# The last down projection of set b in two parts of its tokens, and the old states' copy in eight pieces in the second pass

**Profiler page.** One profiled execution on the slowest core, in us unless ns is written; L12 is line 12 of the kernel. 1 busy time (PEld: TensorE's weight loads), 2 busy tenths in 40 slices (PEclk: granted clock), 3 DMA queues, 4 the chain that ended last, 5 costly groups with the idle time before them and its releaser, 6 DMA issues.

```text
span 1848.6 us, 41240 instructions; the slowest of 8 cores (1823.8 to 1848.6 us)
## 1 busy us (share of the span) xinstructions
PE 1761.0 (95%) x14480; PEld 1135.0 (61%) x14480; DVE 897.2 (49%) x2129; ACT 926.5 (50%) x1801; POOL 230.2 (12%) x433
## 2 busy tenths in 40 slices
PE   6999989989899999999989999999999998999996
PEld 3665556655567776677756666666656665556663
DVE  3221757787452152156886541152127688754214
ACT  3322637777552351357887731252126788773112
POOL 2010111100121111111200001010110210000101
PEclk9999978879999999999989999999999998999998
DMA  9996888755999999679985657386565996542642
GB/s 186 181 152 106 148 123 137 128 93 92 166 175 172 167 198 163 108 124 156 163 151 92 135 86 127 63 141 133 94 101 94 158 160 107 92 82 45 115 80 77
DMA packets 69255, 234.56 MB, mean 127 GB/s; under 512 B 8352, under 2 KB 13088, under 8 KB 68256
## 3 DMA queue, kind: packets, MB, share of 16 engines
q0 software_dynamic: 60688, 211.38, 70.8%
q1 hardware_dynamic: 8368, 20.54, 3.6%
HBM read 428.16 MB, written 13.38 MB: 239 GB/s over the span
## 4 chain that ended last, share of the span: by engine, by line
PE 84%; DVE 5%; issue 4%; ACT 3%; DMA 3%; POOL 0%; DVEq 0%; ACTq 0%; POOLq 0%
PE ps L444 53%; PE ps L497 17%; PE ps L601 4%; PE ps L558 3%; PE ps L465 1%; PE ps L545 1%; DMA ring<-taps 1%; PE ps L453 1%; DMA ring<-wgu 1%; DMA TX_b<-x_in 1%; PE ps L534 1%; DVE yg_a L1074 1%; PE ps L575 1%; PE ps L642 1%; PE ps L589 1%
## 5 line engine op out<-in xcount | busy, mean ns | idle before, releaser
L444 PE MATMUL ps<-yg_a,ring 128*128 128x384 bf16 x2976 | 522.2, 329 | 2.6 <-DMA ring<-wgu 2.2
L444 PE MATMUL ps<-yg_b,ring 128*128 128x384 bf16 (+1 forms) x2976 | 470.3, 312 | 0.4 <-ACT TX_a L868 0.4
L444 PEld LDWEIGHTS ps<-yg_a,ring 128*128 128x128 bf16 x2976 | 290.9, 98 | 193.4 <-issue 5.7
L444 PEld LDWEIGHTS ps<-yg_b,ring 128*128 128x128 bf16 x2976 | 292.3, 99 | 149.5 <-issue 2.5
L1088 DVE TENSOR_TENSOR big_b<-Cp_b,ps 128x384 bf16<-128x384 f32 (+1 forms) x132 | 66.1, 507 | 242.3 <-PE ps L444 153.2
L1088 DVE TENSOR_TENSOR big_a<-Cp_a,ps 128x384 bf16<-128x384 f32 x132 | 71.8, 551 | 225.2 <-PE ps L444 189.4
L497 PE MATMUL ps<-big_a,ring 128*128 128x384 bf16 x1056 | 179.6, 326 | 0.0
L834 ACT ACTIVATE Cp_a<-ps 128x384 f32<-128x384 f32 x132 | 63.8, 489 | 225.9 <-PE ps L444 203.6
L198 ACT ACT_TABLE_LOAD x135 | 173.2, 1283 | 3.5 <-PEq L248 1.1
L834 ACT ACTIVATE Cp_b<-ps 128x384 f32<-128x384 f32 (+1 forms) x132 | 58.9, 454 | 206.2 <-PE ps L444 181.4
L497 PE MATMUL ps<-big_b,ring 128*128 128x384 bf16 (+1 forms) x1056 | 159.0, 308 | 0.0
(11 more groups left out here) (283 smaller groups left out, 2370.8 us busy)
## 6 DMA issues: line engine op xcount, KB each, us to landing
ring<-wgu POOLq DMA_DIRECT2D x132, 512.0 KB, 10.3
ring<-wd POOLq DMA_DIRECT2D x66, 512.0 KB, 7.5
ring<-win POOLq DMA_DIRECT2D x48, 512.0 KB, 9.1
ring<-taps POOLq DMA_DIRECT2D x48, 512.0 KB, 12.7
ring<-wout POOLq DMA_DIRECT2D x24, 512.0 KB, 10.2
ring<-kTs POOLq DMA_DIRECT2D x16, 512.0 KB, 11.0
ring<-vs POOLq DMA_DIRECT2D x16, 512.0 KB, 10.8
ring<-taps POOLq DMA_DIRECT2D x24, 256.0 KB, 8.5
```

The costliest lines, as they stand in the source:

```text
L444: ins = pe.matmul(out, l, m, start=(k == 0), stop=(k == n - 1))
```

**Old kernel.**

| what | value |
|---|---|
| profiled execution, time / span of core 1 | 1850.16 us / 1848.6 us |
| spans of the cores | 1823.8 to 1848.6 us |
| mean granted TensorE clock, core 1 / core 3 | 0.967 / 0.982 |
| TensorE / VectorE / ScalarE / GpSimd busy | 95% / 49% / 50% / 12% |
| copy of the old states: issued at, issue to landing | 199.4 us, 20.0 us |
| DMA share at 185 to 199 / 199 to 210 / 210 to 220 / 1170 to 1250 us | 0.57 / 1.25 / 0.77 / 0.66 |
| granted clock at 210 to 220 / 220 to 235 / 235 to 260 us | 1.00 / 0.98 / 0.78 |
| last two operations of VectorE begin at | 1843.49, 1843.96 us |
| y_out<-x_b, four stores at the end, issue to landing | 3.0 us |

**Computes.**

```python
def swiglu(x, w_gate, w_up, w_down):
    return (jax.nn.silu(x @ w_gate) * (x @ w_up)) @ w_down

def decoder_layer(x, conv4_buf, lru_h0, conv31_buf, mem_k, mem_v, p):
    x = x + FFN_RES * rmsnorm(swiglu(rmsnorm(x, p['g_ff1_pre']), p['ff1_w_gate'], p['ff1_w_up'], p['ff1_w_down']), p['g_ff1_post'])
    mix, new_conv4, new_h, new_conv31 = token_mixer(rmsnorm(x, p['g_mix_pre']), conv4_buf, lru_h0, conv31_buf, p)
    x = x + rmsnorm(mix, p['g_mix_post'])
    x = x + rmsnorm(memory_attention(rmsnorm(x, p['g_mem_pre']), mem_k, mem_v, p['w_q'], p['w_o']), p['g_mem_post'])
    x = x + FFN_RES * rmsnorm(swiglu(rmsnorm(x, p['g_ff2_pre']), p['ff2_w_gate'], p['ff2_w_up'], p['ff2_w_down']), p['g_ff2_post'])
    return x, new_conv4, new_h, new_conv31
```

**Change tried.** The down projection of set b in the last pass runs first for tokens 0 to 255 and then for tokens 256 to 383, all 8 output chunks each time, with the same 11 weight slabs held in the ring for both. Square, sum, norm and residual follow for each part by itself, VectorE does all chunks of both, and the result goes to the tile TX, where each part is contiguous, and from there in four stores per part. GpSimd has no arithmetic left there. The copy of the old states is issued in eight pieces of 176 KB, each after two more of set a's 22 up projections in the last ffn of the second pass. The strings of turns and of PSUM banks follow from this; of them only SyncE's is shown. The host puts y_out's last block together from its two parts.

```diff
     "sync": turns(
-        "m3b8abab2ab2a5b2ab3"),
+        "m3b8abab2am5bmamb2mabababa2b5"),
 }

 PROMPT = {"a": [384, 384, 384], "b": [256, 256, 384]}
 S_IN, S_OUT = 0, 1
+PARTS = ((0, 256), (256, 384))
...
@@ -221,6 +222,11 @@
             found[sid, si] = at, n
             at += 8 * n
     return found
+
+
+def in_parts(sid, si, tag):
+
+    return (sid, si, tag) == ("b", PASSES - 1, "f1")


 X_BLOCK, Y_BLOCK = blocks("f0", n_in), blocks("f1", n_out)
...
@@ -373,7 +379,6 @@
         pe_norm, pe_ffn, pe_mix, pe_att, pe_mem = [sem("pe_" + s) for s in ("norm", "ffn", "mix", "att", "mem")]
         act_norm, act_ffn, act_mix, act_att, act_mem, act_const = [sem("act_" + s) for s in ("norm", "ffn", "mix", "att", "mem", "const")]
         dve_norm, dve_ffn, dve_mix, dve_att, dve_mem, dve_const = [sem("dve_" + s) for s in ("norm", "ffn", "mix", "att", "mem", "const")]
-        pool_norm = sem("pool_norm")
         slab_in = [sem("slab_in%d" % i, 16) for i in range(NRING)]
         in_vecs, in_phased, in_zs, in_h0, in_wlru, in_sel, in_back, in_mem = [
             sem("in_" + s, 16) for s in ("vecs", "phased", "zs", "h0", "wlru", "sel", "back", "mem")]
...
@@ -416,6 +421,11 @@
         def in_tokens(ap):
             return ap.rearrange("p (q j) -> p j q", q=4)

+        def last_out(part, c0, c1=None):
+
+            lo, hi = PARTS[part]
+            return flat(HB.TX[:])[:, 8 * lo + c0 * (hi - lo):8 * lo + (c1 or c0 + 1) * (hi - lo)]
+
         def x_from(tag, g):
             return g.TX if tag == "f0" else g.x

...
@@ -452,6 +462,28 @@
                     pe.wait_ge(*act_norm("sq", si, tag, g.sid, d))
                     ins = pe.matmul(ps[g.stat][:, :n], ones[:, :], g.hT[:, d, :n], start=(d == 0), stop=(d == 7))
                 ins.then_inc(*pe_norm.up("sum", si, tag, g.sid))
+
+            def parts_down(si, tag, g):
+                sid = g.sid
+                for part, (lo, hi) in enumerate(PARTS):
+                    for d in range(8):
+                        yield
+                        wd = {i: slab(si, tag, "wd", i) for i in wd_slabs(d)}
+                        if part == 0 and d == 0:
+                            pe.wait_ge(*dve_ffn("mul", si, tag, sid, NFC - 1))
+                        b = bank(("y", part, d), act_norm, "yg", si, tag, sid, part, d)
+                        for half in range(2):
+                            if half:
+                                yield
+                            for k in range(11 * half, 11 * half + 11):
+                                i = 22 * d + k
+                                ins = pe.matmul(b[:, lo:hi], wd[i // 16][:, (i % 16) * 128:(i % 16 + 1) * 128], g.big[:, k, lo:hi], start=(k == 0), stop=(k == NFC - 1))
+                        ins.then_inc(*pe_norm.up("y", si, tag, sid, part, d))
+                        if part:
+                            slabs.done(pe, [(si, tag, "wd", i) for i in wd_slabs(d)], pe_norm, "y", si, tag, sid, part, d)
+                    yield
+                    pe.wait_ge(*dve_norm("yadd", si, tag, sid, part, 7))
+                    pe.matmul(ps[g.stat][:, lo:hi], ones[:, :], g.xcb[:, lo:hi], start=True, stop=True).then_inc(*pe_norm.up("ysum", si, tag, sid, part))

             def postsum(si, tag, g):
                 n = n_out(g.sid, si, tag)
...
@@ -480,6 +512,9 @@
                     b = bank(("up", si, tag, sid, j), dve_ffn, "mul", si, tag, sid, j)
                     h_group(si, tag, g, b[:, :n], sv[:, 1], n, False).then_inc(*pe_ffn.up("up", si, tag, sid, j))
                     slabs.done(pe, [(si, tag, "gu", j)], pe_ffn, "up", si, tag, sid, j)
+                if in_parts(sid, si, tag):
+                    yield from parts_down(si, tag, g)
+                    return
                 for d in range(8):
                     yield
                     wd = {i: slab(si, tag, "wd", i) for i in wd_slabs(d)}
...
@@ -821,6 +856,27 @@
                 act.wait_ge(*pe_norm("ysum", si, tag, sid))
                 yield from rstd_of("yrstd", si, tag, g, ps[g.stat][:, :n], n, 1.0 / D)

+            def parts_post(si, tag, g, gain):
+                sid = g.sid
+                for part, (lo, hi) in enumerate(PARTS):
+                    for d in range(8):
+                        yield
+                        act.wait_ge(*pe_norm("y", si, tag, sid, part, d))
+                        src = ps[bank_of["y", part, d]][:, lo:hi]
+                        if d >= 3:
+                            act.wait_ge(*dve_norm("yadd", si, tag, sid, part, d - 2))
+                        act.activation(out=g.ysq[d][:, lo:hi], in_=src, func=AF.Square).then_inc(*act_norm.up("ysq", si, tag, sid, part, d))
+                        act.activation(out=g.yg[:, d, lo:hi], in_=src, func=AF.Copy, scale=gain(d)).then_inc(*act_norm.up("yg", si, tag, sid, part, d))
+                    yield
+                    tables(LOGEXP)
+                    act.wait_ge(*pe_norm("ysum", si, tag, sid, part))
+                    act.activation(out=g.sd[:, lo:hi], in_=ps[g.stat][:, lo:hi], func=AF.Ln, bias=epsb[:, :], scale=1.0 / D).then_inc(
+                        *act_norm.up("yrstd_ln", si, tag, sid, part))
+                    yield
+                    tables(LOGEXP)
+                    act.wait_ge(*act_norm("yrstd_ln", si, tag, sid, part))
+                    act.activation(out=g.rstd[:, lo:hi], in_=g.sd[:, lo:hi], func=AF.Exp, scale=-0.5).then_inc(*act_norm.up("yrstd", si, tag, sid, part))
+
             def ffn(si, tag, g):
                 sid = g.sid
                 n = n_in(sid, si, tag)
...
@@ -834,6 +890,9 @@
                     act.activation(out=g.Cp[j % 2][:, :n], in_=ps[bank_of["gate", si, tag, sid, j]][:, :n], func=AF.Silu).then_inc(
                         *act_ffn.up("silu", si, tag, sid, j))
                 li = 0 if tag == "f0" else 1
+                if in_parts(sid, si, tag):
+                    yield from parts_post(si, tag, g, lambda d: vh[:, li, d:d + 1])
+                    return
                 yield from post(si, tag, g, "dn", lambda d: vh[:, li, d:d + 1])

             def mix_front(si, g, c):
...
@@ -1057,10 +1116,9 @@
                         dve.wait_ge(*dve_norm("yadd", si, tag, sid, d - 1))
                     dve.tensor_tensor(out=(g.csum if d < 7 else g.xcb)[:, :n], in0=g.csum[:, :n], in1=g.ysq[d][:, :n], op=ALU.add).then_inc(
                         *dve_norm.up("yadd", si, tag, sid, d))
-                top = 6 if (si, tag, sid) == (PASSES - 1, "f1", "b") else 8
-                for d in range(top + 1):
-                    yield
-                    if d == top:
+                for d in range(9):
+                    yield
+                    if d == 8:
                         dve.wait_ge(*dve_norm("ygr", si, tag, sid, d - 1))
                         dve.tensor_tensor(out=g.x[:, d - 1, :n], in0=xb[:, d - 1, :n], in1=g.yg[:, d - 1, :n], op=ALU.add).then_inc(
                             *dve_norm.up("x", si, tag, sid, d - 1))
...
@@ -1077,6 +1135,28 @@
                         dve.tensor_tensor(out=g.x[:, d - 1, :n], in0=xb[:, d - 1, :n], in1=g.yg[:, d - 1, :n], op=ALU.add).then_inc(
                             *dve_norm.up("x", si, tag, sid, d - 1))

+            def parts_add(si, tag, g):
+                sid = g.sid
+                for part, (lo, hi) in enumerate(PARTS):
+                    for d in range(1, 8):
+                        yield
+                        dve.wait_ge(*act_norm("ysq", si, tag, sid, part, d))
+                        if d > 1:
+                            dve.wait_ge(*dve_norm("yadd", si, tag, sid, part, d - 1))
+                        dve.tensor_tensor(out=(g.csum if d < 7 else g.xcb)[:, lo:hi], in0=g.csum[:, lo:hi], in1=g.ysq[d][:, lo:hi], op=ALU.add).then_inc(
+                            *dve_norm.up("yadd", si, tag, sid, part, d))
+                    for d in range(9):
+                        yield
+                        if d == 0:
+                            dve.wait_ge(*act_norm("yrstd", si, tag, sid, part))
+                        if d < 8:
+                            dve.tensor_tensor(out=g.yg[:, d, lo:hi], in0=g.yg[:, d, lo:hi], in1=g.rstd[:, lo:hi], op=ALU.mult).then_inc(
+                                *dve_norm.up("ygr", si, tag, sid, part, d))
+                        if d:
+                            dve.wait_ge(*dve_norm("ygr", si, tag, sid, part, d - 1))
+                            dve.tensor_tensor(out=last_out(part, d - 1), in0=g.x[:, d - 1, lo:hi], in1=g.yg[:, d - 1, lo:hi], op=ALU.add).then_inc(
+                                *dve_norm.up("x", si, tag, sid, part, d - 1))
+
             def ffn(si, tag, g):
                 sid = g.sid
                 n = n_in(sid, si, tag)
...
@@ -1087,7 +1167,7 @@
                     dve.wait_ge(*pe_ffn("up", si, tag, sid, j))
                     dve.tensor_tensor(out=g.big[:, j, :n], in0=g.Cp[j % 2][:, :n], in1=ps[bank_of["up", si, tag, sid, j]][:, :n], op=ALU.mult).then_inc(
```

(54 more changed lines are left out.)

**Estimate beforehand.** Time was set by back-to-back matmuls then a serial chain at the end, and by TensorE's standstill for a slab around 220 us. 1841.4 - 3.9 - 5 gave about 1832.5 us, range 1823 to 1840.

**Outcome.** Faster: a run takes 1.0% less time than it did.

The changed kernel takes 1821.93 us (median, 1821.25 to 1823.22 in 4 runs) and the kernel before 1840.11 us (1840.07 to 1841.38 in 3 runs); the ratio is 0.990, with a 95% interval of 0.988 to 0.9919. Medians, means and ratios in this document leave out the executions in which the cores of a die ran at a lower granted clock and took longer, as those of 1973.43 us beside these three of the kernel before and, later, of 1869.21 us with two cores at a mean clock of 0.963 and 0.965. Since the time is that of the slowest of eight cores, I also use the mean span of the eight: 1832.7 us before (7 runs, made later, beside the first four experiments) and 1815.2 us after (4 runs), 17.5 us less.

What follows compares the result with a forecast made beforehand.

Steps and rivals of the forecast that it cites:

- 3.9 us gained at the end: After the last matmuls: 10.0 us in place of 16.25, less TensorE's added cost; net gain about 3.9 us.
- 5 by moving the copy: Around 220 us: without the copy's 1408 KB the taps slab arrives earlier by most of TensorE's 6.4 us wait.
- most of the wait: 5 us: Moving the copy brings the taps slab earlier by 5 us of the 6.4 us that TensorE waits for it.
- a few us either way: The clock, 0.78 after the wait, could move the time a few us up or down.
- near 220 us: Place given for TensorE's standstill for a weight slab: around 220 us.
- from the last big matmul to the first multiply: Head of the end chain with 128 tokens in the last part: estimated 2.3 us, before 3.25.
- the sixteen short operations: VectorE's operations in the last part without GpSimd: estimated 3.8 us, where VectorE needed 8.9 before.
- the price of the two parts on TensorE: Last down projection: 176 pairs at 5 ns more each, 0.9 us, and some 1.4 us of waiting for the first part's sum.
- the last store: From the last operation to the end of the span: estimated 3.9 us, before 4.1.
- The new place of the copy: Second pass's last ffn, DMA share 0.6, no TensorE waits: eight pieces of 176 KB should cost nothing.
- the feared 98 ns: Strongest opposite case: 128-column matmuls take over 98 ns, adding 6.7 us, and the slab comes no sooner: about 1844 us.

Runs made afterwards that it cites:

- the first four experiments: Kernel before, copy alone moved: 1828.7 us; changed kernel with copy put back: 1834.3; with a taps slab issued late: 1829.8; with copy in one later piece: 1824.4.

**Why the prediction was wrong in size and right in direction.**

The forecast was 1832.5 us in a range from 1823 to 1840, as 3.9 us gained at the end and 5 by moving the copy. Measured were 1821.9 us. That both edits gain time was right; both terms were too small, and the second of them was half of what it should have been.

**The main cause: the copy's early place cost 10 to 11 us, and not 5.** With the copy alone moved to the second pass the kernel took 1828.7 us, and the mean span of the cores fell by 10.6 us, out of 17.5 for the whole change. With the copy alone put back into the changed kernel the mean rose by 11.3 us. The mechanism was the one forecast: 1408 KB from memory to memory, issued at 199 us in the stage where the DMA engines are full, made a 256 KB slab of taps land some 25 us after its issue in place of 16 to 17, and TensorE stood still for it, 6.2 us in the mean of the cores and 6.4 with the copy put back. With half of the copy in that place the slab landed after 21.3 to 22.3 us and the wait was 3.4 to 4.4 us. The Trainium skill, "DMA: Bandwidth & Descriptors", section "Queues, rings and completion order", says that a DMA engine takes turns between its queues packet by packet. The copy and the slabs went by two queues, and a delay that grows with the copy's bytes agrees with such turns; no run here changed the queue.

**The step that failed: "most of the wait: 5 us", and a clock of "a few us either way".** The wait was counted at less than its full length, and its consequence was left without a price. The whole wait went, 6.4 us, with 1.1 us of shorter waits just ahead. While TensorE stands still its clock falls to 1.2 GHz, and it is still there when the work goes on (from 234 to 241 us in the trace of before, where the wait ends at 237.25). The forty matmuls behind the wait took 4.1 us in place of 2.3; in the mean of the cores, 10.2 us were gained between 220 and 240 us, of which 2.7 are left for the lower clock. That the standstill lowers the clock, and not the traffic, was shown by making TensorE wait 4.5 to 5.1 us for a late slab with no copy at all: all eight cores fell to 0.5 at 233 to 236 us, and 6.8 us were lost by 240 us, 2.0 more than the wait. The clock was no risk to both sides. It was a cost on the side of the gain.

**The place of the wait was misread.** It was said to be near 220 us; it ended at 237.25. A row of waits over 195 to 260 us tells how long a wait was, not when. The timeline would have shown it, with the slow matmuls behind it.

**The end: 3.9 us forecast, 6.3 to 6.4 measured.** The two parts without GpSimd alone, with the copy at its old place, took 1834.3 us, and the mean of the cores fell by 6.2. From the last weight load that stands at the same place in both kernels to the end it is 85.3 us before and 79.0 after. Term by term: from the last big matmul to the first multiply 2.2 us (forecast 2.3), the sixteen short operations 3.4 (3.8), and the price of the two parts on TensorE 2.0 (2.3: 0.9 for shorter matmuls and 1.4 for a wait), of which the wait between the parts is 1.3. The term that was mis-sized is the last store: 2.2 us from VectorE's last operation to the end, where 3.9 had been written, hardly less than the 4.1 of before. The stores of the last part have 128 KB each and land in 1.7 us; those of before had 384 KB and took 3.0.

**What GpSimd cost was not priced either.** In the kernel before, GpSimd did two of the eight chunks of the last norm and residual. With VectorE doing all chunks and nothing else changed, the end in the trace was 2.6 us shorter (13.7 for 16.2) and the mean of the cores 2.4 us less; the time of the slowest core, ratio 0.9991 (0.998 to 1.0001), could not tell it from noise. Half of it is VectorE: four operations took 1.34 us each while GpSimd worked, 0.55 without. The Trainium skill, "Trainium Architecture — The Big Picture", section "What this means for kernel authors", says that these two engines contend for a shared port, as an exclusive lock. The longer operations beside GpSimd's agree with the contention; whether the port is locked or shared they do not tell. The other half comes behind the last operation, 2.9 us for 4.1. VectorE ended with the sixth chunk, and SyncE, which issues in order, had the store of GpSimd's two chunks, ready since 1840.8 us, still behind it; I read it so from the order of the stores, and no run has changed that order alone. That leaves 3.7 of the 6.3 us to the two parts.

**What held.** The new place of the copy costs nothing that could be measured: in eight pieces or in one, the mean of the cores was 1815.2 and 1815.6 us. And the feared 98 ns for a matmul of 128 columns did not come; it was 57, with a weight load every 56 ns (176 in 9.84 us).

**What stays open.** The parts alone and the copy alone give 6.2 + 10.6 = 16.8 us in the mean of the cores, the whole change 17.5; 0.7 us is within what the runs of one kernel differ by (1831.2 to 1834.5 before). Why one execution of the kernel before, the profiled one, had four cores at 0.81 for over 100 us was not found: neither putting the copy back nor making a wait without it brought that clock in a profiled execution. A mean clock below 0.967 was seen in one later run of 1869.21 us as well, whose trace was not kept.

**What to carry to other kernels.**

A transfer that nobody waits for is not free where the DMA engines are full: look for the slab that lands last behind it, and put such a copy into a stage whose share stays well below 1, here 0.54 from 1030 to 1065 us with five of the pieces in it. Price a standstill of TensorE at its length plus what the matmuls behind it lose at 1.2 GHz: here 7.5 us of waiting cost 10.2, and 4.8 cost 6.8. In the last stage count what follows the last operation by itself; two stores of 384 KB or one of 128 KB behind it were 4.1 or 2.2 us. And a single profiled execution is one draw: compare its time with the median before its clock is read as the kernel's.

**What had not been expected of the hardware.**

Half of the copy cost more than half of the time: 5.8 us against 10.2 for the whole. The slab's landing moved nearly with the bytes, 16.9 us after issue without the copy, 21.8 with 704 KB and 25.9 with 1408 KB in the mean of the cores; but the lower clock behind the wait cost 1.9 us after 3.9 us of waiting and only 2.7 after 7.5. And the record of the clock held 0.81 for over 100 us on four of eight cores in one execution, with TensorE busy for 30.4 of 32 us on one of them; no other profiled run here showed it.
